# Attention items as pairs of query blocks, and a new order of the work around them

## What was changed

Every unit now has eight items, each of two query blocks. With dilations 4 and 1 an item has three key blocks (128, 256 and 128 query columns), with dilation 16 two residue classes of two key blocks each. Each item's two heads lie in one tile of 1024 columns, so the multiply-add of the bias and the exp take one instruction for both. The score matmuls of the two heads alternate. A unit's weighted sums open and close their bank within one item. TensorE puts the weighted sums of the group ahead amid the projection steps; VectorE and ScalarE take their copies in another order; the accumulator copies of the first group of a head pair come one group later. The bias table's columns are reordered to match.

```diff
 def unit_items(u):
+
+    nb = unit(u)[5]
+    return [divmod(2 * i, nb) for i in range(8)]
+
+
+def item_parts(u, idx):
+
     hp, g, s, dl, M, nb, KW = unit(u)
-    return [(c, [j for j in (j0, j0 + 1) if j <= nb]) for c in range(dl) for j0 in range(0, nb + 1, 2)]
-
-
-def item_cols(u, j, jj):
-    nb = unit(u)[5]
-    return jj * 256 + (128 if j == 0 else 0), jj * 256 + (128 if j == nb else 256)
+    c, b = unit_items(u)[idx]
+    if nb > 1:
+        return [(c, b, b, 0, 128), (c, b + 1, b, 128, 256), (c, b + 2, b + 1, 384, 128)]
+    return [(c + i, j, 0, 256 * i + 128 * j, 128) for i in range(2) for j in range(2)]
...
-NTMP, NP = 4, 8
+NTMP, NP = 2, 4
...
-        G_ = GROUP_OF[CLOSED_AT[(3 * hp_ + 2, k_ // 2 * 2 + 1)]] + 2
+        G_ = GROUP_OF[ITEM0[3 * hp_ + 2] + k_ // 2 * 2 + 1] + 2
...
-        avail = [GROUPS[G][0] for G in range(5, 67) if G not in NORM_AT and G + 1 not in NORM_AT]
+        avail = [gi for G in range(3, 43) if G not in NORM_AT for gi in GROUPS[G]]
...
-        for h in range(2):
-            bank = self.bank[2 + gi % 2 * 2 + h]
-            if gi >= 2:
-                e.wait_ge(*tk.at("stt", gi - 2, h))
-            else:
-                e.wait_ge(*tk.at("u", KC - 1, -1))
-                e.wait_ge(*tk.at("cv", KC - 1, 3))
-            for jj, j in enumerate(jl):
-                lo, hi = item_cols(u, j, jj)
-                qb0 = j - 1 if j > 0 else 0
-                ins = e.matmul(bank[:, lo:hi], self.kT[s][64 * h:64 * h + 64, c * KW + j * 128:c * KW + (j + 1) * 128],
-                               self.qT[s][64 * h:64 * h + 64, c * M + qb0 * 128:c * M + qb0 * 128 + hi - lo],
-                               start=True, stop=True)
-            ins.then_inc(*tk.inc("sc", gi, h))
+        if gi >= 2:
+            e.wait_ge(*tk.at("stt", gi - 2))
+        else:
+            e.wait_ge(*tk.at("u", KC - 1, -1))
+            e.wait_ge(*tk.at("cv", KC - 1, 3))
+        for c, j, b, col, n in item_parts(u, idx):
+            for h in range(2):
+                hs = slice(64 * h, 64 * h + 64)
+                ins = e.matmul(self.bank[2 + gi % 2 * 2 + h][:, col:col + n],
+                               self.kT[s][hs, c * KW + j * 128:c * KW + (j + 1) * 128],
+                               self.qT[s][hs, c * M + b * 128:c * M + b * 128 + n], start=True, stop=True)
+        ins.then_inc(*tk.inc("sc", gi))
...
-        e.wait_ge(*tk.at("exp", gi, 0))
-        e.wait_ge(*tk.at("exp", gi, 1))
-        for blk, role, pcol, lin in pv_roles(u, unit_items(u)[idx]):
-            grp = lin // 2
-            first = role == "prev" and lin % 2 == 0
-            if first and (u > 0 or grp >= 2):
-                e.wait_ge(*tk.at("acc", u, grp - 2) if grp >= 2 else tk.at("acc", u - 1, 6 + grp))
-            for h in range(2):
-                c0 = h * 256 + lin % 2 * 128
-
-                ins = e.matmul(self.bank[6 + grp % 2][:, c0:c0 + 128],
-                               self.V[s][:, blk, h:h + 2, :].rearrange("p e d -> p (e d)"),
-                               self.P[(2 * gi + h) % NP][:, pcol:pcol + 128], start=(first and h == 0),
-                               stop=(closes_group(role, lin) and h == 1))
-            if closes_group(role, lin):
-                ins.then_inc(*tk.inc("pv", u, grp))
-                ins = None
-
-        if ins is not None:
-            ins.then_inc(*tk.inc("pvi", gi))
+        e.wait_ge(*tk.at("exp", gi))
+        if gi >= 2:
+            e.wait_ge(*tk.at("acc", gi - 2))
+        parts = sorted(item_parts(u, idx), key=lambda part: -part[4])
+        for h in range(2):
+            for i, (c, j, b, col, n) in enumerate(parts):
+                at = h * 256 + (col // 256 * 128 if n == 128 else 0)
+                ins = e.matmul(self.bank[6 + gi % 2][:, at:at + n],
+                               self.V[s][:, c * (nb + 1) + j, h:h + 2, :].rearrange("p e d -> p (e d)"),
+                               self.P[gi % NP][:, h, col:col + n], start=(h == 0 and i == 0),
+                               stop=(h == 1 and i == len(parts) - 1))
+        ins.then_inc(*tk.inc("pv", gi))
...
             before = GROUPS[G - 1] if G > 0 else []
-            for u, k in work[:-1]:
+            half = len(work) // 2
+            for u, k in work[:half]:
                 self.p2_proj(e, u, k)
-            for gi in before[:-1]:
+            for gi in before:
                 self.p2_pv(e, gi)
-            for u, k in work[-1:]:
+            for u, k in work[half:]:
                 self.p2_proj(e, u, k)
-            for gi in before[-1:]:
-                self.p2_pv(e, gi)
...
         for G in range(NG):
             group, work = GROUPS[G], fills(G)
-            for hp, k in NORM_AT.get(G, ()):
-                if k >= 6:
-                    self.norm_reciprocal(e, hp, k)
             self.p2_exp(e, group[0])
-            for u, k in work[:2]:
+            for u, k in work[:1]:
                 self.p2_evac_scalar(e, u, k)
             for gi in group[1:]:
                 self.p2_exp(e, gi)
-            for u, k in work[2:]:
+            for u, k in work[1:2]:
                 self.p2_evac_scalar(e, u, k)
             if G == 0:
                 e.wait_ge(*tk.at("var"))
...
                 e.wait_ge(*tk.at("lnv"))
                 e.activation(out=self.rstd_s[:, :], in_=self.rstd_s[:, :], func=AF.Exp, scale=-0.5
                              ).then_inc(*tk.inc("rstd"))
-            if group[0] in self.ln_item:
-                self.ln_sigmoid(e, self.ln_item[group[0]])
+            for gi in group:
+                if gi in self.ln_item:
+                    self.ln_sigmoid(e, self.ln_item[gi])
+            for u, k in work[2:3]:
+                self.p2_evac_scalar(e, u, k)
             for hp, k in NORM_AT.get(G, ()):
-                if k < 6:
-                    self.norm_reciprocal(e, hp, k)
+                self.norm_reciprocal(e, hp, k)
+            for u, k in work[3:]:
+                self.p2_evac_scalar(e, u, k)
...
+            e.wait_ge(*tk.at("sc", gi))
+            if gi >= NTMP:
+                e.wait_ge(*tk.at("exp", gi - NTMP))
+            e.scalar_tensor_tensor(out=self.tmp[gi % NTMP][:, :], in0=self.pst[1 + gi % 2][:, :], scalar=0.125,
+                                   in1=self.bias[u % 2][:, :, :].rearrange("p e n -> p (e n)"), op0=ALU.mult,
+                                   op1=ALU.add).then_inc(*tk.inc("stt", gi))
+
+        def opens_pair(G):
+            u, idx = ITEMS[GROUPS[G][0]]
+            return u > 0 and u % 3 == 0 and idx == 0
         for G in range(NG):
             work = fills(G)
-            before = GROUPS[G - 1] if G > 0 else []
-            for hp, k in NORM_AT.get(G - 1, ()):
-                if k < 6:
-                    self.norm_product(e, hp, k)
             for gi in GROUPS[G]:
                 stt(gi)
-            for u, k in work[:-1]:
+            half = len(work) // 2
+            for u, k in work[:half]:
                 self.p2_evac_vector(e, u, k)
+            for hp, k in NORM_AT.get(G - 1, ()):
+                self.norm_product(e, hp, k)
+            if G > 1 and opens_pair(G - 2):
+                for gi in GROUPS[G - 2]:
+                    evac_pv(gi)
             if G == 1:
                 e.wait_ge(*tk.at("rstd"))
                 e.scalar_tensor_tensor(out=self.mean_s[:, :], in0=self.mean_s[:, :], scalar=-1.0,
                                        in1=self.rstd_s[:, :], op0=ALU.mult, op1=ALU.mult).then_inc(*tk.inc("nm"))
-            for hp, k in NORM_AT.get(G, ()):
-                if k >= 6:
-                    self.norm_product(e, hp, k)
-            for gi in before[:-1]:
-                evac_pv(gi)
-            for u, k in work[-1:]:
+            if G > 0 and not opens_pair(G - 1):
+                for gi in GROUPS[G - 1]:
+                    evac_pv(gi)
+            for u, k in work[half:]:
                 self.p2_evac_vector(e, u, k)
-            for gi in before[-1:]:
-                evac_pv(gi)
-        for G in (NG, NG + 1):
+        for G in range(NG, NG + 3):
             for hp, k in NORM_AT.get(G - 1, ()):
-                if k < 6:
-                    self.norm_product(e, hp, k)
+                self.norm_product(e, hp, k)
...
```

More of the change, by code:

```diff
@@ L861, in p2_tiles @@
         self.qT, self.kT, self.V = [[x, y] for x, y in zip(slot0, slot1)]
-        self.tmp = [A.alloc("tmp%d" % i, [128, 512], F32) for i in range(3)]
-        self.P = [A.alloc("P%d" % i, [128, 512], BF16) for i in range(6)]
+        self.tmp = [A.alloc("tmp%d" % i, [128, 1024], F32) for i in range(NTMP)]
+        self.P = [A.alloc("P%d" % i, [128, 2, 512], BF16) for i in range(2)]
         self.o_p4b = self.o_p4 + 32 * 1024
@@ L875, in p2_tiles @@
         self.lt2 = [over(nc, "lt2_0", [128, 512], F32, o_oT + 9216), A.alloc("lt2_1", [128, 512], F32)]
-        self.P += [A.alloc("P%d" % i, [128, 512], BF16) for i in range(6, NP)]
-        self.tmp += [A.alloc("tmp%d" % i, [128, 512], F32) for i in range(3, NTMP)]
```

(119 more changed lines are left out.)

## The program it belongs to

```python
q, k, v, glu_in, z_ga, z_gc = split(rms_norm(x) @ w_in)
for g, (window, dilation) in enumerate(((128, 1), (512, 4), (2048, 16))):   # 8 heads of 64 each
    # inside each residue class of the dilation: 128-query blocks, keys of the own and the previous block
    s = einsum('brnqhd,brnkhd->brnhqk', qb, kb) * Dh ** -0.5 + bias
    s = where(valid, s, NEG_INF); lse = logsumexp(s)
    o = einsum('brnhqk,brnkhd->brnqhd', exp(s - lse), vb)
y_attn = einsum over g of softmax_g(lse) * o, @ w_attn_out
y_conv = silu(layer_norm(causal_conv31(glu(glu_in)))) @ w_conv_out
merged = sigmoid(z_ga) * y_attn + sigmoid(z_gc) * y_conv
x = x + rms_norm(merged @ w_mix_out)
x = x + rms_norm(swiglu_ffn(rms_norm(x)))
```

## Where the time went without the edit

| | before |
|---|---|
| measured, median of 3 | 1397.24 us (1396.83 to 1429.89) |
| profiled execution, its own time | 1394.07 us |
| its span on the slowest core | 1392.5 us (cores 1385.0 to 1392.5) |
| PE busy | 1318.5 us, 95% |
| DVE busy | 685.4 us, 49% |
| ACT busy | 559.6 us, 40% |
| POOL busy | 406.5 us, 29% |
| chain that ended last | PE 82%, issue 4%, DVE 3%, ACT 3% |
| score matmuls (L1118) | 552, from 259.6 to 677.1 us |
| weighted-sum matmuls (L1146) | 768 |

### Profiler output for the unedited kernel

One profiled execution on the slowest core, in us unless ns is written; L12 is line 12 of the kernel. 1 busy time (PEld: TensorE's weight loads), 2 busy tenths in 40 slices (PEclk: granted clock), 3 DMA queues, 4 the chain that ended last, 5 costly groups with the idle time before them and its releaser, 6 DMA issues.

```text
span 1392.5 us, 26410 instructions; the slowest of 8 cores (1385.0 to 1392.5 us)
## 1 busy us (share of the span) xinstructions
PE 1318.5 (95%) x9152; PEld 722.0 (52%) x9152; DVE 685.4 (49%) x972; ACT 559.6 (40%) x1087; POOL 406.5 (29%) x491
## 2 busy tenths in 40 slices
PE   3879999999899899989899999999999999999997
PEld 2445556666666666757444444544444444444443
DVE  4769983365566566467744444952222333111223
ACT  4635433376577577576721221731111332111111
POOL 3729994164155136042000000721100111000000
PEclk9989999999999999999999999999999999999999
DMA  9575542323224204174561112618844113444011
GB/s 243 181 188 158 135 136 55 79 67 81 47 52 121 51 23 113 40 129 108 150 136 21 26 16 68 205 32 152 154 76 86 48 46 72 77 77 78 16 61 61
DMA packets 59936, 127.52 MB, mean 92 GB/s; under 512 B 7184, under 2 KB 33824, under 8 KB 59680
## 3 DMA queue, kind: packets, MB, share of 16 engines
q0 software_dynamic: 24416, 56.14, 23.6%
q1 hardware_dynamic: 34096, 64.98, 14.1%
q10 hardware_dynamic: 1296, 4.72, 1.2%
HBM read 155.06 MB, written 22.63 MB: 128 GB/s over the span
## 4 chain that ended last, share of the span: by engine, by line
PE 82%; issue 4%; DVE 3%; ACT 3%; POOL 3%; DMA 3%; SPq 1%; DVEq 0%; ACTq 0%; POOLq 0%
PE ps L343 63%; PE ps L1756 8%; PE ps L1444 4%; PE ps L1146 2%; PE ps L1118 2%; DMA xin<-x_own 2%; POOL usum L505 1%; ACT lnd L1264 1%; DMA u<-u_d 1%; PE ps L1745 1%; DVE xsp L762 1%; SPq L442 1%; PE ps L1640 1%; DVE tmp L1336 1%; POOL stat L481 1%
## 5 line engine op out<-in xcount | busy, mean ns | idle before, releaser
L343 PE MATMUL ps<-h2T,wf 128*128 128x512 bf16 x1408 | 304.2, 379 | 0.0
L343 PEld LDWEIGHTS ps<-h2T,wf 128*128 128x128 bf16 x1408 | 137.8, 98 | 166.1
L343 PE MATMUL ps<-hT_own,wq 128*128 128x512 bf16 x768 | 184.9, 389 | 4.1 <-ACT qT L1206 3.3
L1806 DVE TENSOR_TENSOR aT<-sgf,ps 128x512 bf16<-128x512 f32 x88 | 60.5, 688 | 237.1 <-PE ps L343 237.1
L1773 ACT ACTIVATE sgf<-ps 128x512 f32<-128x512 f32 x88 | 52.7, 599 | 244.9 <-PE ps L343 244.9
L1756 PE MATMUL ps<-wf,aT 128*128 128x512 bf16 x660 | 144.1, 379 | 0.0
L1336 DVE SCALAR_TENSOR_TENSOR tmp<-ps,bias 128x256 f32<-128x256 f32 (+3 forms) x296 | 128.1, 496 | 6.8 <-PE ps L1118 5.1
L343 PE MATMUL ps<-hT_own,wglu 128*128 128x512 bf16 (+1 forms) x640 | 120.1, 342 | 6.9 <-DVE uT L782 4.4
L1226 ACT ACTIVATE P<-tmp 128x256 bf16<-128x256 f32 (+2 forms) x256 | 106.5, 466 | 43.8 <-DVE tmp L1336 43.6
L343 PEld LDWEIGHTS ps<-hT_own,wq 128*128 128x128 bf16 x768 | 71.7, 99 | 87.3 <-issue 17.6
L343 PE MATMUL ps<-hT_own,hT_halo 128*128 128x512 bf16 x512 | 116.4, 379 | 0.0
(11 more groups left out here) (150 smaller groups left out, 1823.5 us busy)
## 6 DMA issues: line engine op xcount, KB each, us to landing
wf<-w_f POOLq DMA_DIRECT2D x55, 512.0 KB, 6.5
wq<-w_qkv POOLq DMA_DIRECT2D x12, 768.0 KB, 8.4
xin<-x_own SPq DMA_DIRECT2D x16, 512.0 KB, 10.8
x<-x_own SPq DMA_DIRECT2D x16, 512.0 KB, 17.4
y<-x SPq DMA_DIRECT2D x15, 512.0 KB, 2.6
bias<-bias SPq DMA_DIRECT2D x12, 512.0 KB, 6.5
xin<-x_halo ACTq DMA_DIRECT2D x9, 512.0 KB, 5.7
u_d<-uT SPq DMA_DIRECT2D x8, 520.0 KB, 4.7
```

The lines of the kernel that those rows point to most:

```text
L343: ins = e.matmul(out, l, r, start=(start and i == 0), stop=(stop and i == len(pairs) - 1))
L1806: e.tensor_tensor(out=self.aT[:, j, qq * 512:(qq + 1) * 512], in0=self.sgf[n % 2][:, :], in1=self.bank[self.p6_pair(n) + 1][:, :], op=ALU. ...
```

## On the chip

Run time went down by 1.1%.

| | before | after |
|---|---|---|
| measured, median | 1397.03 us (1396.31 to 1429.89, 4 runs) | 1380.98 us (1379.21 to 1382.43, 4 runs) |
| ratio after / before | | 0.9886, 95% interval 0.9867 to 0.9906 |
| profiled execution, its own time | 1394.07 us | 1380.63 us |
| span on its slowest core | 1392.5 us | 1379.1 us |
| first score matmul, slowest core | 259.6 us | 260.8 us |

Medians are over all runs, ratios over fast runs alone, as some executions, the one of 1429.89 us among them, fall into a slower state whatever the kernel. The kernel became 16 us faster, 1.1%, and by the profiles the gain lies in the attention stage: from the first score matmul to the last weighted sum it takes 408.3 us where it took 424.5, in the mean of the eight cores. In the kernel after, scores are L1091, weighted sums L1116, projections L320, bias additions L1285 and copies into the accumulator L1267.

The account below looks back on a forecast made before the run. The prediction took TensorE to bound the kernel, in the attention stage too. Savings of 10 us idle time, 4 us clock and 7 us TensorE work summed to 21 us, giving 1376 us, range 1364 to 1389.

Parts of the forecast that it names:

- Where TensorE is the bound and where it stands still: Attention stage: TensorE bounds; at three head-pair passages it idles 5.2, 4.9 and 4.8 us, scores queuing behind VectorE's normalisations.
- The wait that comes back: Third group of each new head pair: TensorE waits for VectorE's late accumulator copy, 1.5 to 2 us, three times.
- Idle time, 10 us saved: Passages between head pairs: bias additions moved first save 15 us of TensorE idle time, less 5 coming back.
- Clock, 4 us saved: Stretches holding the head-pair passages: low granted clock costs about 5 us in all, of which 4 are saved.
- TensorE's work, 7 us saved: Attention-stage scores and weighted sums: overlap and fewer switches save 4 to 9 us, 7 as the middle.
- fewer switches: TensorE in the attention stage: 148 items become 96, so fewer switches between kinds of work, worth about 3 us.
- better overlap of alternating heads: Score matmuls: alternating heads may overlap better, bringing scores from 30 us after the change to about 24.
- The other side, 1424 us by the sigmoid chains on ScalarE: Sigmoid chains ahead of projection copies hold TensorE 1 us per group; 48 groups give back 48 us, about 1424 us.

## Afterwards

### Why the prediction was right in its outcome, and where it was wrong

The prediction was 1376 us, within a range of 1364 to 1389; 1380.98 us was measured. It forecast 21 us saved, 10 of idle time, 4 of low clock and 7 of TensorE's work; 16 came, 3.7, 1.7 and 10.6. That the total came near is in part luck: the first two terms were 8.6 us too large and the third 3.6 us too small.

**The main cause.** The new items in larger groups bring the gain, and the new order of the work around them does not add to it. With the new items and the old order of normalisation and accumulator copies the kernel took 1376.95 us, 19.7 us less than the kernel before on the same chip; with the new order as well it took 1380.98 us, 16 us less. Of these 16 us, 10.6 are TensorE's own work and 5.4 are idle time (22.3 to 18.6 us, average of the cores) and low clock (8.5 to 6.8 us). About half of the 10.6 us comes from TensorE's going into the 64-row score matmuls 48 times instead of 76: a kernel with the changed items and 95 such blocks took 1388.49 us, 7.5 us more than with 48, at the same matmuls and 0.8 us less idle time. That is 0.16 us a block, or 0.21 us by the starts of the matmuls, and 4.5 to 5.8 us for 28 blocks. The other half is read from the traces and was not tried by itself. Some 4 us of it lie at the scores as well: in the kernel before, where scores had to wait for VectorE, each head of each item waited for its own bias addition, and such a block of eight took 1.2 us from its first start to the next projection, where an undisturbed one took 0.33. About 1 us is not traced to a cause.

**Where TensorE is the bound and where it stands still: right.** The prediction put the losses at the three passages between head pairs, by the order on VectorE. With the new order alone put into the kernel before, 16.3 us were saved (1377.85 us against 1394.18); idle time fell from 22.3 to 10.2 us and the clock loss from 8.5 to 1.7 us, at the same TensorE work.

**The wait that comes back: right in its mechanism, mis-sized.** The prediction said that TensorE would wait 1.5 to 2 us, three times, for the accumulator copy that the new order holds back. The weighted sums do wait for it, but for 3.4 us each time, so 10 us came back and not 5. VectorE's side was right (5.5 us forecast; 5.7 us from the start of the scores at 378.85 to the end of the copy at 384.53). TensorE's side was not: the prediction gave it 4 us of scores and projection, and it has 0.55 us of scores and 1.73 us of projection (eight matmuls of 216 ns), 2.3 us in all, since those groups have three projection steps and the half that goes first, rounded down, is one. With all three steps ahead of the sums in just these three groups the kernel took 1369.45 us, 11.5 us less.

**Idle time, 10 us saved: wrong, 3.7 us.** Besides the stall above, the prediction took for granted that the new order is what clears the passages in the changed kernel. It is not: with the old order put back on the changed items the kernel took 1376.95 us, 4 us less than with the new one, at 15.7 us of idle time instead of 18.6, and no score waited for VectorE any more. The longer groups already gave VectorE its room. Each half of the change alone leaves less idle time (15.7 us with the new items, 10.2 us with the new order) than both together (18.6 us), because the new order delays a copy that the new items need sooner: now every item fills a whole bank, so a group fills both. The rest are small new waits in the stage, on the slowest core 2.4 us for a gate weight from memory, and 2.0 us and 1.1 us for projection copies.

**Clock, 4 us saved: mis-sized, 1.7 us**, for the same reason. The stalls of 3.4 us are still followed by a low clock (0.77, 0.50 and 0.88 of full speed in the three 2 us stretches from 384 us). Where the stalls were taken away the loss was 2.6 us.

**TensorE's work, 7 us saved: mis-sized, 10.6 us**, above the 4 to 9 us that it allowed. The prediction divided the time of a block of scores by eight and called it the price of a score matmul, so that 88 more of them seemed to cost 1 us. A good part of the block's time belongs to the block: sixteen 128-column scores take 0.55 us together, and eight alone 0.33. It did allow 3 us for fewer switches, but counted items (148 to 96) and not blocks, and had no row for the price. The better overlap of alternating heads, which it allowed up to 6 us, brought nothing: with the heads one behind the other the kernel took 1380.67 us, the same.

The scores are matmuls that use half of the array's rows among matmuls that use all. The Trainium skill, page "TensorEngine Tiling (Array Packing)", section "Tiling Modes", "Key Properties", says that changing the tiling mode, and not just the tile, drains TensorE. The trace agrees: 152 ns into the scores and 148 ns out of them, where 56 and 26.5 are the steps within each kind.

**The other side, 1424 us by the sigmoid chains on ScalarE: did not happen.** Four groups carry two chains, and behind one of them TensorE waited 1.1 us for a copy, once in the whole stage.

### What to carry to other kernels

Price a kind of matmul by the block and not by the piece: read the time of two block sizes, and what is left at size zero is the cost of going in and out, which larger groups save. When a change both enlarges the groups and reorders the work at a tight place, try each half by itself; here the new order alone gave 16 us, the new items alone 20 us, and both together 16 us, or 27 us with one split put right. Where a wait is moved to another consumer, count what that consumer has in front of it in exactly that group, with the rounding of its split. And look inside the busy time: waits too short to be listed as idle can stretch a block of work to several times its length.

### What the runs showed of the hardware

Two things had not been expected. A passage into 64-row matmuls and back costs TensorE about 0.2 us by the starts of the matmuls (0.16 us by the time of the kernel with 47 more blocks), as much as six to eight 128-column score matmuls.

Scores of the two heads, which lie on different halves of the rows, overlap whatever their order: 128 columns every 26.5 ns when the heads alternate and every 27.4 ns when all of head 0 comes first, where a 128-row matmul of 512 columns takes 216 ns, or 54 ns for 128. The Trainium skill, page "TensorEngine Tiling (Array Packing)", section "Tiling Modes", "Key Properties", says that different tiles can run in parallel. The trace agrees, and shows that up to four matmuls written in a row for the same half do not spoil it.
